# A periodic, deeper wait in a stream of indirect row gathers

### What is the reference?

```python
def peer(h, wq, keys1, keys2, u_tab, v_tab):            # h: 256 tokens x 1024
    def chunk(xc):                                       # 128 tokens at a time
        ...                                              # scores, top 16 per head
        eidx = jnp.take_along_axis(cidx, pos, axis=-1)   # 128 tokens x 8 heads x 16 picks
        g = jax.nn.softmax(best, axis=-1)
        a = jnp.einsum('chkd,cd->chk', u_tab[eidx], xc)
        wgt = (jax.nn.gelu(a.astype(jnp.float32)) * g).astype(xc.dtype)
        return jnp.einsum('chk,chkd->cd', wgt, v_tab[eidx])
    return lax.map(chunk, xt).reshape(B, L, D)
```

### Which lines change?

From gather 64 on, every gather whose number is a multiple of 16 (the first and the seventeenth of each turn, 28 in all) waits for the landing of the fourth gather ahead of it instead of the tenth; all others keep the tenth.

```diff
         def awaited(n):
 
-            m = n - (6 if n < 64 else 10)
+            m = n - (6 if n < 64 else 4 if n % 16 == 0 else 10)
             return None if m < 0 else row_place(*TURNS[m // GROUP], m % GROUP)
```

### What did one profiled run look like?

How to read it: one execution, slowest core, us unless ns; L and a number is a source line. 1 busy time by engine, 2 the same in 40 slices (tenths; PEclk the granted TensorE clock), 3 DMA queues, 4 the chain that set the end, 5 groups by cost and what they waited for, 6 DMA issues and landing times. The chain is left out here.

```text
span 1687.7 us, 18144 instructions
## 1 busy us (share of the span) xinstructions
PE 1438.6 (85%) x6234; PEld 803.4 (48%) x6234; DVE 878.0 (52%) x1980; ACT 324.7 (19%) x646; POOL 502.8 (30%) x540
## 2 busy tenths in 40 slices
PE   7998999999999999999899999493939493939376
PEld 6875645444443444348787679341414141414122
DVE  3988125223232323245324379979393939471844
ACT  3123313111010101130113311421212121221010
POOL 3000000000000000000000035777767777777673
PEclk9999999999999999999999999796969697969799
DMA  9776773999999999984225049999999999999996
GB/s 313 270 255 225 274 292 123 429 425 428 429 429 428 429 429 429 428 306 150 100 100 187 1 171 387 409 409 410 409 409 410 409 399 410 409 407 409 399 393 272
DMA packets 135277, 565.40 MB, mean 335 GB/s; under 512 B 11497, under 2 KB 17430, under 8 KB 122732
## 3 DMA queue, kind: packets, MB, share of 16 engines
q1 hardware_dynamic: 60588, 295.66, 43.9%
q0 software_dynamic: 74416, 268.84, 40.4%
q10 hardware_dynamic: 208, 0.09, 0.0%
HBM read 563.49 MB, written 1.06 MB: 335 GB/s over the span
## 5 line engine op out<-in xcount | busy, mean ns | idle before, releaser
L1036 PE MATMUL psum<-ring,arena 128*128 128x512 f32 x772 | 352.4, 613 | 171.9 <-DMA ring<-in_peer_v_dram,attnT 171.9
L409 PE MATMUL psum<-ring,arena 128*64 128x512 f32 (+1 forms) x1552 | 343.8, 594 | 1.4 <-DVE arena L1860 1.4
L2163 DVE CUSTOM_DVE_ANT_0 scratch<-ring,psum 128x1024 f32<-128x1024 f32 x216 | 260.0, 1219 | 161.5 <-DMA ring<-in_peer_u_dram,attnT 153.6
L1036 PEld LDWEIGHTS psum<-ring,arena 128*128 128x128 f32 x772 | 148.5, 196 | 373.0 <-issue 228.4
L1184 POOL DMA_INDIRECT dft<-in_peer_u_dram,attnT x10 | 9.5, 949 | 979.7 <-DVE attnT L2133 976.4
L409 PE MATMUL psum<-actT,ring 128*128 128x256 f32 (+1 forms) x1424 | 260.5, 344 | 6.3 <-issue 3.9
L409 PEld LDWEIGHTS psum<-actT,ring 128*128 128x128 f32 x1424 | 232.4, 193 | 34.9 <-issue 10.8
L1184 POOL DMA_INDIRECT ring<-in_peer_v_dram,attnT x218 | 211.2, 969 | 72.9 <-issue 53.4
L1184 POOL DMA_INDIRECT ring<-in_peer_u_dram,attnT x216 | 204.0, 944 | 83.6 <-issue 49.5
L409 PEld LDWEIGHTS psum<-ring,arena 128*64 128x64 f32 (+1 forms) x1552 | 110.6, 137 | 219.2 <-issue 205.8
L1478 ACT ACTIVATE arena<-ident,attnT 128x128 f32<-128x128 f32 x226 | 85.8, 398 | 273.2 <-PE psum L1036 271.1
(11 more groups left out here) (391 smaller groups left out, 1385.6 us busy)
## 6 DMA issues: line engine op xcount, KB each, us to landing
ring<-in_w_gate_dram SPq DMA_DIRECT2D x32, 2048.0 KB, 12.2
ring<-in_w_up_dram SPq DMA_DIRECT2D x32, 2048.0 KB, 16.4
ring<-in_w_down_dram SPq DMA_DIRECT2D x32, 2048.0 KB, 13.8
ring<-in_w_in_dram SPq DMA_DIRECT2D x15, 2048.0 KB, 14.6
ring<-in_ada_w_dram SPq DMA_DIRECT2D x12, 2048.0 KB, 10.6
ring<-in_w_out_dram SPq DMA_DIRECT2D x4, 2048.0 KB, 8.2
ring<-in_peer_wq_dram SPq DMA_DIRECT2D x4, 2048.0 KB, 16.8
ring<-in_w_attn_out_dram SPq DMA_DIRECT2D x2, 2048.0 KB, 12.1
```

Source lines behind the costliest of these rows:

```text
L409: return nc.tensor.matmul(o, lhsT, rhs, start=(k == 0), stop=(k == n - 1))
L1036: last = nc.tensor.matmul(psum[:, 4 + 2 * t + n, :], diag[:, i, :], rowbufs[b][:, n * 512:(n + 1) * 512], start=first, stop=final)
L2163: V.tensor_tensor_reduce(dotjunk[:, i % junk, :], rowbufs[b], x, 1.0, 0.0, ALU.mult, ALU.add, dots[:, t, k:k + 1]).then_inc(ev("dotted"), 1)
```

### How long did it take before?

| what | value |
|---|---|
| time, median of 3 (lowest to highest) | 1691.24 us (1690.21 to 1692.32) |
| profiled execution, its own time | 1689.58 us |
| its span | 1687.7 us |
| DMA queue q0 (the gathers and GpSimd's other DMAs) | 268.84 MB, 40.4% of 16 engines' span |
| GpSimd busy, 1100 to 1150 us | 36.77 us of 50 (39 gathers) |
| TensorE busy, 1100 to 1150 us and 1150 to 1200 us | 49.90 us and 21.86 us of 50 |
| GpSimd waits from 1060 us, on VectorE (line 2163) and on TensorE (line 1036) | 8.7 us in 28 waits; 10.2 us in 27 waits |
| last gather issued; first wait of the end's chain that is a landing | 1666.58 us; 1662.77 us, 9.02 us long |
| rate from 1600 to 1610 us and 1610 to 1620 us | 355 and 373 GB/s |

### What was expected?

The prediction took the row gathers, at 1.28 us each on the DMA engines, to bound the kernel from about 1055 to 1670 us. Adding most of a 7.8 us steady loss from 28 drains gave 1698 us, range 1689 to 1715 us.

### What happened to the run time?

Change in run time: +3.3%.

The changed kernel took 1748.93 us (median of 8 runs, 1743.17 to 1751.27) against 1691.66 us for the kernel before (8 runs, 1688.91 to 1693.81). The ratio is 1.0332, 95% interval 1.0314 to 1.0350: 57 us slower. The profiled span went from 1687.7 to 1744.4 us, 56.7 us more.

The account below looks back on a forecast made before the run.

Parts of the forecast that it names:

- Where it acts: From about 1055 to 1670 us the row gathers alone set the pace, 1.28 us each; every gap goes to the end undiminished.
- The standing depth: GpSimd's 1.24 us against 1.28 us transfers wins back only 0.6 us in sixteen issues; stream stays about four deep.
- the loss per drain: Behind each drain the next gather lands after 5.4 us against four transfers' 5.12 us: 0.28 us lost, 28 times, 7.8 us.
- The better estimate: Gap of 2.81 us before the issue at 1034.72 us lost 1.7 us; 28 such places would cost 48 us.
- The way to the other side: Three gathers feed the engines, shallow queue avoids dips at 1600 to 1620 us costing about 2 us: some 1687 us; faster 0.10.

### Why the forecast had the direction and missed the size

The forecast was slower, 1698 us, with a range of 1689 to 1715 us; the kernel took 1748.93 us against 1691.66 us before. The direction and the place were right for the reason given; the price of one drain was not.

**The main cause.** At each of the 28 places the wait for the fourth gather ahead leaves only three gathers of 1.28 us in the engines' queue (a drain), and the engines run short before the next gather's data arrives, then take about 10 us to come back to their full 409 GB/s. Each drain cost 2.05 us (57.3 us in 28). Waiting at the same 28 places for the fifth ahead instead cost 0.52 us per drain (14.5 us in all), and for the sixth ahead nothing that can be told (1692.78 us against 1692.03 us). With the fourth ahead at only 14 places the kernel lost 26.2 us.

**Where it acts: right.** The forecast said that the gather stream alone sets the pace from 1055 us on and that every gap in it goes to the end. The mean cycle of 16 gathers grew by 1.98 us, from 20.80 to 22.78 us; 27 cycles make 53.5 us, and the span grew by 56.7 us.

**The standing depth: right, and not what cost the time.** The forecast said that GpSimd's 1.24 us per issue cannot rebuild the queue against transfers of 1.28 us, so that it stays about four gathers deep. From 1200 to 1600 us 4.5 gathers were in flight on average instead of 8.9, and they landed 6.4 us after issue instead of 12.0 us. With the sixth ahead awaited at the same places they landed after 7.2 us, and nothing was lost that can be told. With the sixth ahead awaited at every gather they landed after 6.9 us and 10 us were lost (1701.68 us), so a shallow queue is not free under every rule of waiting.

**The step that failed: the loss per drain was taken to end with the first gather behind it.** The forecast set 0.30 + 5.1 = 5.4 us from the landing of the fourth ahead to the landing of the gather behind the drain, against four transfers of 5.12 us, and so 0.28 us per drain. That sum came out, by luck: over the 28 drains of the changed kernel this distance was 5.34 us on average, but made up of 0.77 us to the issue (not 0.30) and 4.58 us to the landing (not 5.1), two errors that cancel. What was left out is the refill. The next four gathers were issued 1.25 to 1.30 us apart on average, but the first of them landed 2.06 us behind its predecessor, the second 1.86 us, the third 1.58 us and the fourth 1.38 us; 1.28 us is the full pace. These four excesses are 0.78 + 0.58 + 0.30 + 0.10 = 1.76 us, and with the 0.2 us by which 5.34 us exceeds four transfers they make the 1.98 us per cycle. So the forecast had 0.28 us per drain where 2.05 us was measured. One drain shows it. The first fence has the four gathers from the drain on, from the timeline of the changed kernel:

```profile
1319.33 0.94 POOL L1184 DMA_INDIRECT ring<-in_peer_u_dram,attnT  x1 [3.56 <-PE psum L1036]
1320.57 0.94 POOL L1184 DMA_INDIRECT ring<-in_peer_u_dram,attnT  x1 [0.30 <-PE psum L1036]
1321.82 0.94 POOL L1184 DMA_INDIRECT tok<-in_peer_u_dram,attnT  x1 [0.30 <-issue]
1323.06 0.94 POOL L1184 DMA_INDIRECT tok<-in_peer_u_dram,attnT  x1 [0.30 <-issue]
```

The second has the time to landing of these four, each from the view of line 1184 cut to that gather alone:

```profile
DMA to landing us min/median/max: 4.3/4.3/4.3
...
DMA to landing us min/median/max: 5.1/5.1/5.1
...
DMA to landing us min/median/max: 5.9/5.9/5.9
...
DMA to landing us min/median/max: 6.0/6.0/6.0
```

Start plus landing gives 1323.6, 1325.7, 1327.7 and 1329.1 us: steps of 2.1, 2.0 and 1.4 us. The model of a queue that serves one gather each 1.28 us as soon as one is there does not hold just after the engines have run short. The row packets show it too: the median stays at 0.16 us, but 4.0% of them took longer than 0.2 us, nine tenths of these within 12 us of the first issue behind a drain, against 0.4% in the kernel before.

**The better estimate was at hand.** The kernel before had one such place, a gap of 2.81 us at 1034.72 us, after which the rate fell to 328 and 349 GB/s for 10 us, 1.7 us lost. Four gathers were in flight there, one of which landed 0.02 us later: a drain to three, as in the changed kernel. The forecast named the 48 us that 28 such places would cost, but ended its range 24 us above the kernel before. The place held the refill that the sum left out: 28 times 1.7 us is within 10 us of the 57.3 us measured.

**The way to the other side** was that three gathers keep the engines fed and a shallow queue avoids dips. With the fourth ahead awaited the rate fell from 409 GB/s to between 359 and 378 GB/s in every stretch of 50 us from 1150 to 1700 us, and even with the sixth ahead awaited at the same places nothing was gained.

**Readers as a rival reading.** The profile often puts the idle time before a drained gather down to TensorE or VectorE, which read the rows and free the buffers. They are not what held it: at all 28 drains GpSimd started 0.76 to 0.79 us after the landing of the fourth ahead, and at the same gathers the kernel before, with the same readers, had gaps of only 0.30 to 0.39 us.

**The fixed part of a gather.** The 4.3 us to landing of the drained gather shown, less 0.94 us of issuing and 1.28 us of transfer at the full pace, leaves 2.1 us. The Trainium skill, page "DMA: Bandwidth & Descriptors", section "Anatomy of one DMA — SWDGE (gpsimd) path", states a fixed part of about 2.0 us for a DMA issued by GpSimd, most of it the receipt of the last write. The size agrees with these 2.1 us; what they are made of this trace does not show. An estimate by that page's fit, 2.0 us plus 524,288 bytes over its 436 GB/s, is 3.2 us per gather; with the measured 0.77 us to the issue and 0.94 us of issuing, the gather behind a drain would land after 4.9 us, inside the 5.12 us of four transfers, and nothing would be lost. The measured 2.05 us per drain decides.

**What stays open.** That the engines are slow to come back is shown (with the fourth ahead awaited at 14 places, a share of 0.94 and 0.96 at 333 and 330 GB/s behind one drain, against 1.03 and 410 GB/s ahead of it), and that a few row packets hold them up to 1.1 us each is shown too. Why these packets take so long was not tried. Why the wait for the sixth ahead costs 10 us at every gather and nothing at every sixteenth is open as well.

### What carries over to other kernels?

Before a wait on a stream of transfers is made deeper, count what is left in flight at the moment the wait ends, and compare it with the time from there to the next data plus a margin for the refill: here five gathers of 1.28 us left were free, four cost 0.52 us and three 2.05 us each time. By an estimate from these traces 4.06 us had to be bridged (the 5.34 us to the next landing less its own 1.28 us): three gathers are 3.84 us, four 5.12 us and five 6.40 us, so the 1.06 us to spare with four was too little for the refill and the 2.34 us with five was enough. When the trace before already has a place where the same thing happens by accident, take the loss in GB/s over the whole dip there as the price per place, rather than a sum that assumes the full rate at once. And where the issuer is only 3% faster than the transfers, as with 1.24 us against 1.28 us here, lost depth comes back by only 0.04 us per gather. That cost little here, since each such wait leaves the same three gathers in flight however deep the queue was before: 1.87 us per drain with 32 gathers between drains and 2.05 us with 16.

### What did the runs show of the hardware that was not expected?

After a drain the DMA engines showed 7 to 9 tenths busy while moving 253 to 380 GB/s for about 7 us. In stretches of 5 us behind another drain the share fell from 1.03 to 0.94 and 0.96 while the rate fell from 410 to 333 and 330 GB/s: the busy share of the DMA engines alone hides most of the loss, the rate shows it. The share stays up because a few packets of 4 KB are counted busy for 0.2 to 1.1 us, where the median is 0.16 us. And the time from issue to landing fell by half, from 12.0 to 6.4 us, in the slower kernel: a short landing time was a sign of a shallower queue, not of a faster one. Holding the whole stream at six in flight cost 10 us (1.0061, interval 1.0041 to 1.0082), while waiting for the sixth ahead at only every sixteenth gather cost nothing that can be told (1.0010, interval 0.9998 to 1.0022).
